# V transposed once beside the last two projection tiles, stored by token in DRAM, and loaded per chunk of the scan

**Trace summary.** The page is one execution under the profiler, slowest core; times in us unless marked ns, Lnnn a source line. Parts: engine busy times, 40 slices in busy tenths (PEclk is TensorE's granted clock), DMA queues, the critical chain, the costliest instruction groups (busy, mean ns, idle before and its releaser), DMA issues. The chain is left out here.

```text
span 1090.6 us, 32048 instructions
## 1 busy us (share of the span) xinstructions
PE 1006.8 (92%) x14407; PEld 907.8 (83%) x14407; DVE 643.8 (59%) x954; ACT 426.6 (39%) x708; POOL 405.3 (37%) x372
## 2 busy tenths in 40 slices
PE   5699999999999999994699999999999998699997
PEld 3399999999989889984699999998999987366685
DVE  5440059675457211255678888888888885456532
ACT  5351101101124343122456655565556653444311
POOL 8111112211206321312456555656766664312200
PEclk9699999999999999996699999999999999899999
DMA  9612422111122110000000000000000000631331
GB/s 360 261 39 70 173 78 78 39 39 39 39 83 83 39 39 1 1 1 11 2 4 4 4 4 4 4 4 4 4 4 4 4 3 12 243 146 30 124 116 58
DMA packets 30036, 61.46 MB, mean 56 GB/s; under 512 B 3352, under 2 KB 21444, under 8 KB 28748
## 3 DMA queue, kind: packets, MB, share of 16 engines
q1 hardware_dynamic: 29900, 59.42, 15.4%
HBM read 49.68 MB, written 9.73 MB: 54 GB/s over the span
## 5 line engine op out<-in xcount | busy, mean ns | idle before, releaser
L681 PE MATMUL ps<-input_rounded,weights_rounded 128*128 128x386 f32 x768 | 263.9, 344 | 4.1 <-DVE input_rest L788 2.8
L683 PE MATMUL ps<-input_rounded,weights_rest 128*128 128x386 f32 x768 | 260.6, 339 | 0.0
L682 PE MATMUL ps<-input_rest,weights_rounded 128*128 128x386 f32 x768 | 260.3, 339 | 0.0
L1414 POOL TENSOR_TENSOR arena<-arena,lvl 128x512 f32<-128x512 f32 x108 | 138.8, 1299 | 77.0 <-ACT arena L1330 46.5
L470 POOL TENSOR_TENSOR weights_rest<-arena,weights_rounded 128x2048 fp32r<-128x2048 f32 x16 | 75.8, 4736 | 211.2 <-ACT weights_rounded L515 211.2
L681 PEld LDWEIGHTS ps<-input_rounded,weights_rounded 128*128 128x128 f32 x768 | 145.1, 189 | 10.9 <-issue 7.5
L682 PEld LDWEIGHTS ps<-input_rest,weights_rounded 128*128 128x128 f32 x768 | 145.2, 189 | 0.5
L683 PEld LDWEIGHTS ps<-input_rounded,weights_rest 128*128 128x128 f32 x768 | 145.4, 189 | 0.0
L1128 PE MATMUL ps<-arena 64*64 64x64 f32 x2880 | 105.9, 224 | 17.3 <-issue 13.4
L1128 PEld LDWEIGHTS ps<-arena 64*64 64x64 f32 x2880 | 94.5, 137 | 22.9 <-issue 15.7
L1138 PE MATMUL ps<-arena 64*64 64x64 f32 x2880 | 104.8, 223 | 4.4 <-DVE arena L1540 4.1
(11 more groups left out here) (247 smaller groups left out, 1702.9 us busy)
## 6 DMA issues: line engine op xcount, KB each, us to landing
arena<-in_w_in SPq DMA_DIRECT2D x16, 1024.0 KB, 5.2
arena<-in_ada_w SPq DMA_DIRECT2D x7, 1024.0 KB, 5.1
mix_scratch<-zc SPq DMA_DIRECT2D x4, 1158.0 KB, 9.5
out<-arena SPq DMA_DIRECT2D x9, 512.0 KB, 2.9
zc<-in_x_sample SPq DMA_DIRECT2D x4, 1024.0 KB, 8.8
hT<-in_ada_w SPq DMA_DIRECT2D x4, 1024.0 KB, 11.9
zc<-in_w_out SPq DMA_DIRECT2D x4, 1024.0 KB, 14.1
arena<-in_x_sample SPq DMA_DIRECT2D x8, 512.0 KB, 3.6
```

What stands on the lines that cost most here:

```text
L681: pe.matmul(o, w_hi[:, k, cut], hi_of_h[:, k, cols_b], start=(k == 0), stop=False)
L682: pe.matmul(o, w_hi[:, k, cut], lo_of_h[k][:, cols_b], start=False, stop=False)
L683: last = pe.matmul(o, w_lo[:, k, cut], hi_of_h[:, k, cols_b], start=False, stop=(k == KT - 1))
L1414: pool.tensor_tensor(Um[l % 3], UT, lvl[:, l, :].unsqueeze(1).to_broadcast([P, 2 * PAIRS, C]), ALU.mult).then_inc(q_um[l], 1)
```

**Old kernel.**

| what | value |
|---|---|
| median of three runs | 1093.18 us (1092.97 to 1093.39) |
| profiled execution, its own time | 1092.3 us |
| its span | 1090.6 us |
| mean granted TensorE clock over the span | 0.969 |
| PE busy | 1006.8 us (92%) |
| VectorE (DVE) busy | 643.8 us (59%) |
| ScalarE (ACT) busy | 426.6 us (39%) |
| GpSimd (POOL) busy | 405.3 us (37%) |
| projection, last tile's matmuls issued | until about 483.2 us |
| scan, first matmul | 497.52 us |

**Reference program.**

```python
z = h @ p['w_in']
za, zb, zc, gc = jnp.split(z, [OFF_B, OFF_C, OFF_G], -1)
...
zc = centred_shift(zc, p['mu'])
r, k, v, lw, la = jnp.split(zc, [W_C, 2 * W_C, 3 * W_C, 3 * W_C + N_DIR * LORA_W], -1)
...
def step(s, inp):
    r_t, w_t, k_t, v_t, kk_t, a_t = inp
    sa = jnp.einsum('bhvk,bhk->bhv', s, kk_t)
    s = (s * w_t[:, :, None, :] - sa[..., None] * (kk_t * a_t)[:, :, None, :]
         + v_t[..., None] * k_t[:, :, None, :])
    return s, jnp.einsum('bhvk,bhk->bhv', s, r_t)
...
s_fwd, y_fwd = rwkv7_scan(s0_fwd, rh, hd(decay[:, :, 0]), hd(kd[:, :, 0]), vh, kk, hd(a[:, :, 0]), False)
s_bwd, y_bwd = rwkv7_scan(s0_bwd, rh, hd(decay[:, :, 1]), hd(kd[:, :, 1]), vh, kk, hd(a[:, :, 1]), True)
```

**Change tried.** V is turned once, in part one. Beside tiles 30 and 31, TensorE does 36 transposes of 128x128 (9 for each of the four channel groups, in 12 batches of 4, 4 and 1), two batches behind each column block, into PSUM banks 6 and 7. ScalarE copies the even batches to a staging buffer, VectorE the odd ones, and SyncE stores each channel group to DRAM by token. The reciprocal of the key norms moves from mix step 11 to mix step 9, since the banks are wanted. The 12 spreading matmuls wait for all copies. In the scan, `transpose_v` and `v_by_token` go; SyncE loads each chunk's V by four DMAs into `UV`, and `rhs_begin` waits for them. The second gram product waits for the masks of the chunk before in place of `q_v`; all else keeps its order. The diff, with context cut:

```diff
@@ -66,6 +66,7 @@
...
 MIXES = TILES.count("mix")
+V_GROUPS = [(a, g) for a in range(4) for g in range(3)]
 RING = 3
@@ -128,6 +129,7 @@
...
         gate_dram = nc.dram_tensor("gate_scratch", [2, D_MODEL], F32, kind="Internal").ap()
+        v_dram = nc.dram_tensor("v_scratch", [W, PAIRS * P], F32, kind="Internal").ap()
         mix_dram = nc.dram_tensor("mix_scratch", [8, P, W], F32, kind="Internal").ap()
@@ -225,6 +227,9 @@
...
         ss, rs = small[:, 0:9], small[:, 9:18]
+
+        v_stage = [ring[:, slot_of("z", len(PIECES) - 3 + h), 0:9 * P] for h in range(2)]
+        V_AT = len(TILES) - 2
@@ -281,6 +286,9 @@
...
         s_lwt = sem1("lw_tanh_ready")
+        s_vp = sem1("v_transposed")
+        s_vs = [sem1("v_by_token_even"), sem1("v_by_token_odd")]
+        s_vd = [sem1(f"v_stored_{h}") for h in range(2)]
         s_cv = sem1("conv_b_done")
@@ -404,6 +412,15 @@
...
                         spill(2, T[:, 6:8, :], s_yb, 2, s_sb)
+                for a in range(4):
+                    block = v_stage[a % 2].rearrange("p (i c) -> p i c", i=9)
+                    for by in range(2):
+                        sp.wait_ge(s_vs[by], (3 * a + 4 - by) // 2)
+                    sp.dma_start(v_dram[TP:TP + SEQ, P * a:P * a + P], block[:, 0, :]).then_inc(s_vd[a % 2], 16)
+                    sp.dma_start(v_dram[TS:TS + DEC_SEQ, P * a:P * a + P].rearrange("(i p) c -> p i c", p=P),
+                                 block[:, 1:9, :]).then_inc(s_vd[a % 2], 16)
+                for h in range(2):
+                    sp.wait_ge(s_vd[h], 64)
                 sp.wait_ge(s_gst, 32)
@@ -551,8 +568,19 @@
...
+                def v_by_token(at):
+                    a, g = V_GROUPS[at]
+                    if a >= 2:
+                        act.wait_ge(s_vd[a % 2], 32)
+                    n = min(4, 9 - 4 * g) * P
+                    act.wait_ge(s_vp, at + 1)
+                    act.activation(v_stage[a % 2][:, 512 * g:512 * g + n], ps[:, 6 + at % 2, 0:n], ACT.Copy).then_inc(s_vs[0], 1)
+
                 round_weights(1)
                 for j, kind in enumerate(TILES):
+                    if j >= V_AT:
+                        v_by_token(2 * NB * (j - V_AT))
+                        v_by_token(2 * NB * (j - V_AT) + 2)
                     h, z = j % 2, zbanks(j)
@@ -581,6 +609,8 @@
...
                         act.activation(as3(T[:, 4 + i, :]), z, ACT.Tanh, scale=0.5).then_inc(s_th, 1)
+                    if j >= V_AT:
+                        v_by_token(2 * NB * (j - V_AT) + 4)
                     if h and (j + 3) // 2 < len(PIECES):
@@ -661,6 +691,18 @@
...
                                   start=True, stop=True).then_inc(s_ks, 1)
+
+                def transpose_v(at):
+                    a, g = V_GROUPS[at]
+                    pe.wait_ge(s_mix, 9 + a)
+                    if at == 0:
+                        pe.wait_ge(s_kd, NB * PAIRS)
+                    if at >= 2:
+                        pe.wait_ge(s_vs[at % 2], at // 2)
+                    for i in range(4 * g, min(4 * g + 4, 9)):
+                        c = TP if i == 0 else TS + P * (i - 1)
+                        last = pe.transpose(ps[:, 6 + at % 2, P * (i - 4 * g):P * (i - 4 * g) + P], vT[:, a, c:c + P], eye[:, :])
+                    last.then_inc(s_vp, 1)
@@ -685,6 +727,10 @@
...
                         layer_norm(NB * (j - MIX0 - 1) + b)
+                    if j >= V_AT:
+                        at = 2 * (NB * (j - V_AT) + b)
+                        transpose_v(at)
+                        transpose_v(at + 1)
                     if MIX0 + 6 <= j <= MIX0 + 9 and b == 0:
@@ -701,6 +747,8 @@
...
                 pe.wait_ge(s_kr, 1)
+                for by in range(2):
+                    pe.wait_ge(s_vs[by], len(V_GROUPS) // 2)
                 for a in range(PAIRS):
@@ -883,7 +931,18 @@
...
+                def v_by_token(at):
+                    a, g = V_GROUPS[at]
+                    if a >= 2:
+                        dve.wait_ge(s_vd[a % 2], 32)
+                    n = min(4, 9 - 4 * g) * P
+                    dve.wait_ge(s_vp, at + 1)
+                    dve.tensor_copy(v_stage[a % 2][:, 512 * g:512 * g + n], ps[:, 6 + at % 2, 0:n]).then_inc(s_vs[1], 1)
+
                 for j, kind in enumerate(TILES):
+                    if j >= V_AT:
+                        for n in range(NB):
+                            v_by_token(2 * (NB * (j - V_AT) + n) + 1)
                     h, z = j % 2, zbanks(j)
@@ -921,7 +980,7 @@
...
                                                  op0=ALU.mult, op1=ALU.add).then_inc(s_mix, 1)
-                        if i == 11:
+                        if i == 9:
                             dve.wait_ge(s_kd, NB * PAIRS)
@@ -974,8 +1033,7 @@
...
         q_bonus = sem2("bonus_summed")
-        q_vt = sem2("v_transposed")
-        q_v = sem2("v_by_token")
+        q_vl = [sem2(f"v_landed_{s}") for s in range(2)]
         q_g = [sem2(f"products_ready_{d}") for d in range(2)]
@@ -1069,6 +1127,19 @@
...
                         sp.dma_start(S[1][r, d], state_in[d, g]).then_inc(q_sl, 16)
+
+                def load_v(n):
+                    earlier(sp, q_state, n - 1)
+                    earlier(sp, q_yb, n - 1)
+                    for d in DIRS:
+                        rows = v_dram[STARTS[n][d]:STARTS[n][d] + C, :].rearrange("t (a g j) -> t g a j", a=PAIRS, g=2)
+                        for g in range(2):
+                            h = head(d, g, 0)
+                            sp.dma_start(UV[n % 2][OTHER[d], d, h:h + PAIRS, :], rows[:, g]).then_inc(q_vl[n % 2], 16)
+
+                sp.wait_ge(q_init, 1)
+                for n in range(N):
+                    load_v(n)
                 sp.wait_ge(q_fc, 1)
@@ -1087,14 +1158,6 @@
...
-                def transpose_v(n):
-                    earlier(pe, q_m[1], 2 * n)
-                    for d in DIRS:
-                        for a, g in HEADS:
-                            last = pe.matmul(ps[OTHER[d], 6 + (g ^ d), C * a:C * a + C], chunk(vT, n, d)[HALVES[g], a, :],
-                                             eyes[HALVES[g], :], start=True, stop=True)
-                    last.then_inc(q_vt, 1)
-
                 def gram(n, d):
@@ -1102,7 +1165,7 @@
...
                     else:
-                        pe.wait_ge(q_v, 2 * (n + 1))
+                        earlier(pe, q_m[1], 2 * n)
                     for a, g in HEADS:
@@ -1145,7 +1208,7 @@
...
                     earlier(pe, q_ye, 2 * n)
-                    pe.wait_ge(q_v, 2 * (n + 1))
+                    pe.wait_ge(q_vl[n % 2], 64 * (n // 2 + 1))
                     pe.wait_ge(q_m[0], 2 * (n + 1))
@@ -1246,9 +1309,6 @@
...
                         product(n2, 4)
-                    if 0 <= n0 < N:
-                        transpose_v(n0)
-                    if 0 <= n2 < N:
                         update(n2, 4)
@@ -1307,15 +1367,6 @@
...
                         act.activation(dend[:, n % 2, d, :], LA[:, d, :, end], ACT.Copy).then_inc(q_dend, 1)
-
-                def v_by_token(n):
-                    act.wait_ge(q_vt, n + 1)
-                    earlier(act, q_state, n - 1)
-                    earlier(act, q_yb, n - 1)
-                    for d in DIRS:
-                        act.activation(UV[n % 2][OTHER[d], d].rearrange("p (k a) c -> p k a c", k=2),
-                                       ps[OTHER[d], 6:8, 0:C * PAIRS].rearrange("p k (a c) -> p k a c", a=PAIRS),
-                                       ACT.Copy).then_inc(q_v, 1)
@@ -1377,8 +1428,6 @@
...
                         copy_y(n2, 2)
-                    if 0 <= n1 < N:
-                        v_by_token(n1)
                     if 0 <= n2 < N:
```

**Effect.** Change in run time: +0.51%.

| what | before | after |
|---|---|---|
| median, same chip | 1092.97 us (1092.44 to 1093.39, 5 runs) | 1098.37 us (1097.85 to 1098.67, 5 runs) |
| span of the profiled execution | 1090.6 us | 1096.1 us |
| PE busy | 1006.8 us | 996.7 us |
| ACT busy | 426.6 us | 408.1 us |

The ratio is 1.0051, with a 95% interval of 1.0037 to 1.0064: the change made the kernel 5.4 us slower. TensorE is busy 10 us less, and the kernel takes 5.5 us more.

A forecast was written before the change was run, and what follows sets the result against it. TensorE's back-to-back work and the late spreading in part one were taken to set the loss, scan steps waiting on VectorE's factor: 3.1 + 3.0 - 1.4 = +4.7 us, giving 1097.9 us, range 1094.0 to 1101.5 us.

The forecast's parts named there:

- The scan's steps gain nothing: Steady scan step: V's transposes fill TensorE's wait for VectorE's factor, so their 0.9 us becomes idle and step length stays.
- The scan's start gains 1.4 us: Start of the scan: the first transposes, ahead of the first low-rank product with nothing to hide behind, save 1.4 us.
- The 31 added transposes that run before part one's last column block ends cost 3.1 us: Part one, where TensorE runs tiles back to back: 31 transposes at 0.1 us each ahead of the last block, +3.1 us.
- The spreading matmuls start 3.0 us late: End of part one: 12 spreading matmuls wait for ScalarE's batch 10 copy behind two tile copies, delaying the barrier 3.0 us.
- Stores and loads cost nothing: Stores end under the spreading and a load has over a step to land, so both were given nothing.

**Why the prediction was right, and where its terms were off.**

The forecast was 1097.9 us, +4.7 us; measured were 1098.37 us, +5.4 us. The main cause of the loss is in part one: the 36 added transposes and the wait of the spreading matmuls for ScalarE's last copy of V. With part one's half of the change alone, on the old scan, the kernel took 1099.42 us, 6.84 us more than the kernel before, which took 1092.58 us beside it.

- **The scan's steps gain nothing.** Said: the transposes of V fill a wait of TensorE for a factor that VectorE computes, so their 0.9 us per step turn into idle time. Right. The step stayed at 22.18 us, and TensorE's idle time ahead of that update rose from 4.4 to 17.1 us over the scan. With transposes, copies and loads all left out of the scan, the kernel took only 2.75 us less; with the transposes one place later in the list, behind the update, it took 10.2 us more. What the work costs is set by its place.
- **The scan's start gains 1.4 us**, since there the transposes of V stood ahead of the first low-rank product with nothing to hide behind. Right: 1.35 us (the first work behind the barrier came 7.42 us later, the first sum of the decays 6.07). A further 0.2 to 0.5 us in the scan was not forecast.
- **The 31 added transposes that run before part one's last column block ends cost 3.1 us.** Right in kind, sized a little low: 3.41 us, 0.11 us each and not 0.10, read from when tiles 29 and 31 were copied out.
- **The spreading matmuls start 3.0 us late, since they wait for ScalarE's last copy of V, which stands behind the two copies of the last tile.** Right: 3.13 us, of which TensorE was idle for 2.33 us. With ScalarE's copy put ahead of the two tile copies, TensorE's idle time fell from 2.33 to 0.69 us and the kernel took 1095.57 us, +2.99 us in place of +5.40.
- **Not foreseen: the clock.** In the profiled execution of the change the granted clock fell for about 3 us behind the idle stretch, and the spreading took 11.03 us. With the same part one and the old scan it stayed at full level and the spreading took 9.67 us. So it is no fixed term of the sum, and how often it is paid no run shows.
- **Stores and loads cost nothing.** Nothing speaks against it: the 72 loads of 64 KB land in 2.3 us in the median, the steady step did not change, and from the end of the spreading to the first work behind the barrier it is 3.14 us where it was 3.11. No kernel left out the loads or the stores alone.

The terms as the profile has them are 3.41 + 3.13 + 1.38 - 1.35 = +6.57 us, less 0.5 us by which this execution was already ahead at tile 29 and 0.6 us that the scan and part three gave back, and that is the span's +5.5 us. So the mechanism was right and its terms were near (4.7 us forecast, 3.41 + 3.13 - 1.35 = 5.19 us read), but that the total came this close is in part luck: +1.38 us of clock and -1.1 us from the two other places, none of them forecast, nearly cancel.

The 0.5 us ahead of tile 29 showed in all three profiles with the new part one (-0.50, -0.36, -0.32 us) and in neither of the two others with the old one (+0.21, +0.02). It is there already at 46 us, in ScalarE's first copies of the normalised input (-0.50, -0.38, -0.34 us), before anything that the change adds has run; where it comes from stays open.

**What to carry to other kernels.**

Before work is moved off a full engine, look at what ends the wait that follows it: here a group of 0.9 us that ran while another engine's result was awaited cost nothing where it stood, however high the engine's busy share, and cost 0.76 us one place later. Work that is brought in to replace it has to be held against the path of its new stage, and a wait that asks for the last of several copies costs what stands ahead of that copy in its engine's list; the order of one list was worth 1.6 us of idle time here. TensorE, 92% busy over the kernel, lost 18 us of transposes in the scan, and the scan became less than 2 us shorter (first work behind the barrier +7.42 us, last sum of the decays +5.57 us).

**What the runs showed of the hardware.**

The granted clock of TensorE fell to its lower level, 1.2 GHz, in one execution and stayed at the higher one, 2.4 GHz, in another with the same instructions and the same idle time of 2.33 us ahead of 12 matmuls; that was worth 1.36 us (11.03 against 9.67 us). At the scan's start, within the 4.7 us in which TensorE stood idle or less than 1 us behind them, the clock fell to the lower level in every profiled execution. The moment at which the clock rose again, read from windows of 1 us, lay between 19.3 and 23.5 us behind the first work after the barrier. Between executions with the same scan, the third sum of the decays came later by about half of what the clock rose later: 0.62 us for 1.16 us (the kernel before, and the old scan with the new part one), 0.52 us for 1.05 us (the changed kernel, and the same with ScalarE's copy put first). Two pairs fit this, and no run isolates it.

Transposes of 128x128 float32 in a stream of matmuls, at the full clock, cost 0.11 us each. The Trainium skill ("TensorE: Matmul & The Clock Gate", Part 4) has the transpose mode as the path that turns a full 128x128 in one go, with a copy out of PSUM behind it. The trace agrees, and here the wait for one such copy, 0.60 us long and last in ScalarE's list, left TensorE idle for 2.33 us, against 3.41 us for the 31 transposes ahead of it.
